# Loading the modulation and norm vectors during the last chunk pair, and turning the state behind tile 0's output product

### What does this kernel compute?

```python
h  = x * (1 + sc1) + sh1
z  = h @ w_in
A  = RWKV-7 time mixing, chunk after chunk, with a state per head   # new_wkv_prompt is its last state
B  = forgetting attention (the sample sequences read 4096 cached positions from 256 pages)
mixed = sigmoid(gate_a) * (A @ w_up_a) + sigmoid(gate_b) * (B @ w_up_b)
x1 = layer_norm(DN_ALPHA * x + g1 * (mixed @ w_o), ln1_g, ln1_b)
h2 = x1 * (1 + sc2) + sh2
...
# PEER: per token 8 heads, each picks 16 of 16384 experts and reads a row of u_tab and one of v_tab
act = gelu(einsum('td,thkd->thk', h2, u_tab[idx]))
ffn = einsum('thk,thkd->td', gate * act, v_tab[idx])
y  = layer_norm(DN_ALPHA * x1 + g2 * ffn, ln2_g, ln2_b)
```

### Which lines change?

The buffers `bc` and `ln` are dropped, and five rows of the buffer `mix` hold their contents; `mix` lives longer for that, and so do `state` and `vm`. SyncE issues the five broadcast loads (512 KB each, as they land in all 128 partitions) in its loop over gate rows, at q = 10, behind a wait for the last value turn that reads `mix`. TensorE's turn of the state and its last fold of the value sums stand behind the four parts of tile 0's output product, in fixed banks 0 and 1, which the deviation products of the second group take next. ScalarE takes both results behind the phase end, and SyncE stores the state behind the loads of the rows and keys.

```diff
@@ psum_jobs
-    ring("state", f"vt{NG - 1}")
-
     for u in range(4):
         fixed((4, 5, 7, 3)[u], f"wo0_{u}_0")
+    fixed(0, "state")
+    fixed(1, f"vt{NG - 1}")
     for c in range(NC):
         fixed((0, 1, 2, 6)[c], f"dev1_{c}")
@@ SyncE
                 if q in (6, 10):
                     late_weights({6: "u0A0", 10: "u0A1"}[q])
+                if q == 10:
+                    full(sp, f"vw{NCH}")
+                    sp.wait_ge(mod_out[0], 4 * 64)
+                    sp.wait_ge(mod_out[1], 4 * 64)
+                    load(bc[:, 0, :], scratch_m[8:9, 0:D].to_broadcast([P, D]), x2_in)
+                    load(bc[:, 2, :], scratch_m[8:9, 2 * D:3 * D].to_broadcast([P, D]), an_in)
+                    load(ln[:, 1, :], ln1_b.to_broadcast([P, D]), an_in)
+                    load(ln[:, 0, :], ln1_g.to_broadcast([P, D]), an_in)
+                    load(bc[:, 1, :], scratch_m[8:9, D:2 * D].to_broadcast([P, D]), an_in)
...
-            read(sp, "state")
-            store(new_wkv_prompt.rearrange("l o h i j -> i (l o h) j"),
-                  buf("xt")[0:64, :].rearrange("i (h j) -> i h j", h=H))
...
             sp.wait_ge(phase_end, 3 * (CHAIN + 1))
-            sp.wait_ge(mod_out[0], 4 * 64)
-            sp.wait_ge(mod_out[1], 4 * 64)
-            load(bc[:, 0, :], scratch_m[8:9, 0:D].to_broadcast([P, D]), x2_in)
             x_rows(0)
-            load(bc[:, 2, :], scratch_m[8:9, 2 * D:3 * D].to_broadcast([P, D]), an_in)
-            load(ln[:, 1, :], ln1_b.to_broadcast([P, D]), an_in)
-            load(ln[:, 0, :], ln1_g.to_broadcast([P, D]), an_in)
-            load(bc[:, 1, :], scratch_m[8:9, D:2 * D].to_broadcast([P, D]), an_in)
             load(buf("key_rows")[:, 0:P], peer_keys1.rearrange("l n c -> (l n) c"), key_in)
             load(buf("key_rows")[:, P:2 * P], peer_keys2.rearrange("l n c -> (l n) c"), key_in)
             load(buf("const_d"), consts[:, CONST_D:CONST_COLS], blocks_in)
+            read(sp, "state")
+            store(new_wkv_prompt.rearrange("l o h i j -> i (l o h) j"),
+                  buf("xt")[0:64, :].rearrange("i (h j) -> i h j", h=H))
             sp.wait_ge(stored, OUTPUTS[0])
@@ TensorE
-            pe.wait_ge(state_ready, NCH + 1)
-            o = begin("state")
-            ...
-            channels(NG - 1)
             end_phase(pe, CHAIN)
...
             pe.wait_ge(mixed_ready, 1)
             pe.wait_ge(first_wo_in, 128)
             for u in range(4):
                 first_out(u, 0)
+            pe.wait_ge(state_ready, NCH + 1)
+            o = begin("state")
+            for c in range(NC):
+                ins = turn(o[0:64, P * c:P * (c + 1)], state[:, c, :])
+            end(ins, "state")
+            channels(NG - 1)
             for c in range(NC):
                 deviation(1, c)
@@ ScalarE
             sums_done(7)
-            take("state", buf("xt")[0:64, :], bank("state")[0:64, :])
-            channels(NG - 1)
             end_phase(act, CHAIN)

             full(act, f"rs0_{NC - 1}")
             link(fn(inv_norm[:, 0:1], eps[:, 1:2], ACT.Sqrt))
+            take("state", buf("xt")[0:64, :], bank("state")[0:64, :])
+            channels(NG - 1)
```

More of the change, by code:

```diff
@@ L188 @@
     ("wring0", 4096, LOAD, PRE), ("wring1", 4096, LOAD, PRE), ("wlate0", 2048, CHAIN, LATE), ("wlate1", 2048, CHAIN, LATE),
-    ("mix_r", NC * TT, PROJ, NORM), ("mix", (MS - NC) * TT, PROJ, CHAIN), ("prev", MS * TT, PROJ, PROJ), ("z9", MS * 9, PROJ, FOX),
+    ("mix_r", NC * TT, PROJ, NORM), ("mix", (MS - NC) * TT, PROJ, LATE), ("prev", MS * TT, PROJ, PROJ), ("z9", MS * 9, PROJ, FOX),
     ("shift_out", 512, FOX, SAMPLE),
@@ L202 @@
     ("wkv", 2048, PRE, OUT), ("wkv_tmp", 2048, CHAIN, OUT), ("gate", NC * TT, SAMPLE, NORM), ("lam", NC * NCH, PRE, CHAIN),
-    ("vm", 2 * W, CHAIN, CHAIN),
+    ("vm", 2 * W, CHAIN, NORM),
     ("g", 2 * H * P, CHAIN, CHAIN), ("bkn", 2 * NC * P, CHAIN, CHAIN), ("uv", 3 * W, CHAIN, CHAIN),
     ("inv", 2 * NC * C, CHAIN, CHAIN), ("inv_t", 2 * NC * C, CHAIN, CHAIN), ("y", 2 * NC * C, CHAIN, CHAIN),
-    ("xt", 2 * NC * C, CHAIN, OUT), ("r_sb", NC * C, CHAIN, CHAIN), ("state", NC * C, CHAIN, CHAIN),
+    ("xt", 2 * NC * C, CHAIN, OUT), ("r_sb", NC * C, CHAIN, CHAIN), ("state", NC * C, CHAIN, NORM),
     ("o_t", NC * TT, CHAIN, LATE),
     ("mixed", KD * SPAN, CHAIN, LATE), ("sg", 3 * SPAN, CHAIN, LATE),
-    ("x2", D, NORM, LATE), ("bc", 3 * D, NORM, LATE), ("bmod", 2 * 512, SAMPLE, PRE), ("an_rows", 2 * P, SAMPLE, PRE),
-    ("ln", 2 * D, NORM, LATE), ("x1", NT * D, NORM, LATE), ("h2", 5 * D, NORM, LATE),
+    ("x2", D, NORM, LATE), ("bmod", 2 * 512, SAMPLE, PRE), ("an_rows", 2 * P, SAMPLE, PRE),
+    ("x1", NT * D, NORM, LATE), ("h2", 5 * D, NORM, LATE),
     ("key_t", 2 * P, NORM, LATE), ("key_rows", 2 * P, NORM, LATE),
@@ L534, in hybrid_step @@
         scratch_g = nc.dram_tensor("scratch_gates", (P, 16, TT), F32, kind="Internal").ap()
-        bc, ln, x2 = blocks("bc", 3), blocks("ln", 2), buf("x2")
+        bc = buf("mix")[:, 0:3 * D].rearrange("p (k d) -> p k d", k=3)
+        ln = buf("mix")[:, 3 * D:5 * D].rearrange("p (k d) -> p k d", k=2)
+        x2 = buf("x2")
         x1, h2, h2_t = blocks("x1", NT), blocks("h2", 5), mixed
@@ L951, in _ @@
                     sp.wait_ge(h2_ready, 2 * NT)
-                    load(buf("bc")[0:8, :], scratch_m[0:8, 0:3 * D], sample_mods_in)
+                    load(buf("mix")[0:8, 0:3 * D], scratch_m[0:8, 0:3 * D], sample_mods_in)
                     sp.wait_ge(h2_ready, 2 * NT + 1)
@@ L1587, in _ @@
                     early(gp, 3 * LEVELS + 3 * e2 + 2)
-            pe.wait_ge(state_ready, NCH + 1)
-            o = begin("state")
-            for c in range(NC):
-                ins = turn(o[0:64, P * c:P * (c + 1)], state[:, c, :])
-            end(ins, "state")
-            channels(NG - 1)
             end_phase(pe, CHAIN)
```

### Where does the old version spend its time?

How to read it: one execution, slowest core, us unless ns; L and a number is a source line. 1 busy time by engine, 2 the same in 40 slices (tenths; PEclk the granted TensorE clock), 3 DMA queues, 4 the chain that set the end, 5 groups by cost and what they waited for, 6 DMA issues and landing times.

```text
span 2306.0 us, 30565 instructions
## 1 busy us (share of the span) xinstructions
PE 1945.0 (84%) x10462; PEld 797.1 (35%) x10462; DVE 1593.5 (69%) x3657; ACT 312.4 (14%) x675; POOL 1278.4 (55%) x1562
## 2 busy tenths in 40 slices
PE   5999999897989888889889689998777777777677
PEld 4444445533445676423333123332111111111111
DVE  2898799765655379567667876666687776767752
ACT  1112333431121112111000101000000000000000
POOL 1343233223544235666667666667677777777774
PEclk7999999888999999999999999999999999999999
DMA  9786777697787649999999999999999999999997
GB/s 319 270 284 214 236 248 266 219 350 251 273 304 245 225 152 378 405 407 406 402 402 404 389 390 405 402 399 401 408 402 408 402 399 409 396 409 397 410 409 293
DMA packets 264737, 794.75 MB, mean 345 GB/s; under 512 B 33344, under 2 KB 64868, under 8 KB 264072
## 3 DMA queue, kind: packets, MB, share of 16 engines
q0 software_dynamic: 191008, 680.63, 77.3%
q1 hardware_dynamic: 73592, 112.32, 14.0%
HBM read 781.66 MB, written 11.17 MB: 344 GB/s over the span
## 4 chain that ended last, share of the span: by engine, by line
PE 34%; DMA 32%; POOL 16%; issue 9%; DVE 7%; ACT 1%; SPq 0%; PEld 0%; POOLq 0%; PEldq 0%; DVEq 0%; ACTq 0%
DMA arena<-in_peer_v,arena 25%; POOL arena L1030 16%; PE banks L1055 12%; PE banks L1730 7%; DMA arena<-in_cache_v 3%; PE banks L1357 3%; PE banks L1233 2%; DMA arena<-in_peer_u,arena 2%; DMA arena<-in_w_ada 2%; PE banks L1240 1%; DVE arena L2243 1%; DVE arena L3021 1%; ACT arena L1800 1%; DVE arena L2248 1%; PE banks L1061 1%
## 5 line engine op out<-in xcount | busy, mean ns | idle before, releaser
L1730 PE MATMUL banks<-arena 128*32 128x512 f32 x2048 | 928.0, 605 | 248.5 <-DMA arena<-in_peer_v,arena 243.1
L3021 DVE CUSTOM_DVE_ANT_0 arena<-arena,banks 128x1024 f32<-128x1024 f32 x496 | 603.8, 1218 | 360.3 <-DMA arena<-in_peer_u,arena 356.8
L1030 POOL DMA_INDIRECT arena<-in_peer_v,arena x520 | 498.4, 958 | 269.3 <-PE banks L1730 141.3
L1030 POOL DMA_INDIRECT arena<-in_peer_u,arena x520 | 495.6, 953 | 200.4 <-issue 151.9
L1730 PEld LDWEIGHTS banks<-arena 128*32 128x32 f32 x2048 | 181.9, 109 | 910.3 <-DMA arena<-in_peer_v,arena 518.0
L1055 PE MATMUL banks<-arena 128*128 128x128 f32 (+6 forms) x1352 | 350.0, 416 | 9.0 <-DMA arena<-in_peer_wq 3.0
L1800 ACT ACTIVATE arena<-banks 128x512 f32<-128x512 f32 (+12 forms) x360 | 153.9, 428 | 1090.6 <-PE banks L1762 344.0
L1006 POOL DMA_DIRECT2D arena<-in_cache_k x256 | 137.4, 537 | 285.9 <-DVE arena L2248 186.7
L1055 PEld LDWEIGHTS banks<-arena 128*128 128x128 f32 (+1 forms) x1352 | 215.9, 194 | 148.2 <-issue 130.8
L1006 POOL DMA_DIRECT2D arena<-in_cache_v x256 | 137.8, 538 | 213.9 <-PE banks L1357 161.3
L2243 DVE TENSOR_TENSOR arena<-arena 128x512 f32<-128x512 f32 x256 | 174.2, 681 | 18.3 <-DMA arena<-scratch_queries 16.5
(11 more groups left out here) (312 smaller groups left out, 1631.5 us busy)
## 6 DMA issues: line engine op xcount, KB each, us to landing
arena<-in_cache_k POOLq DMA_DIRECT2D x256, 256.0 KB, 3.4
arena<-in_cache_v POOLq DMA_DIRECT2D x256, 256.0 KB, 4.4
arena<-in_w_ada SPq DMA_DIRECT2D x12, 2048.0 KB, 14.0
arena<-in_w_in SPq DMA_DIRECT2D x10, 2048.0 KB, 12.1
arena<-in_peer_wq SPq DMA_DIRECT2D x16, 1024.0 KB, 17.3
arena<-in_peer_u,arena POOLq DMA_INDIRECT x520, 10.7
arena<-in_peer_v,arena POOLq DMA_INDIRECT x520, 10.6
scratch_gates<-arena SPq DMA_DIRECT2D x16, 256.0 KB, 3.6
```

Of the source, the lines that this page charges most:

```text
L1030: nc.gpsimd.indirect_dma_start(gathered[:, j, :], None, tables[kind[0]][:, :], OFF(ap=index, axis=0)).then_inc(row_in[j], 16)
L1730: ins = mm(acc[u][32 * j:32 * (j + 1), :], spread[:, n % 2, b, :], gathered_row(("v", t, x))[:, 512 * u:512 * (u + 1)], start=x < 4, stop= ...
L3021: release(nc.vector.tensor_tensor_reduce(out=row, in0=row, in1=h2[:, t, :] if x < WIDE_AT else h2_wide, scale=1.0, scalar=0.0, op0=MUL, op ...
```

### How fast was the old version?

| | |
|---|---|
| measured, median of 3 | 2308.14 us |
| the profiled execution | 2307.67 us |
| its span | 2306.0 us |
| TensorE, VectorE, ScalarE, GpSimd busy | 84%, 69%, 14%, 55% |
| last chunk ends on VectorE | about 798.4 us |
| tile 0's output product on TensorE | from 801.37 us |
| first gather of expert rows | 845.08 us |

### What was predicted before the run?

TensorE's order was taken to set the time where the change acts. The terms 0 + 0.3 + 1, less some chance of the clock, gave about +0.7 us: 2308.8 us, between 2304.5 and 2313.

### Faster or slower?

New time over old: 1.0025, so close to no change.

Over 20 runs each, the kernel takes 2310.18 us after the change (2303.72 to 2314.94) and 2304.24 us before (2298.29 to 2310.58). The ratio is 1.0025 with a 95% interval of 1.0016 to 1.0034, so the change costs between 4 and 8 us. The median of before is here that of the longer series, not of the three runs told above.

The account below looks back on a forecast made before the run.

Parts of the forecast that it names:

- moving the turn and the fold off the path wins nothing, as TensorE does the same work in another order: Output product starts some 2.3 us earlier, 2.3 us of work follows it; deviation products same time or 0.5 us later.
- VectorE's earlier norm and GpSimd's earlier folding don't shorten the chain: Tile 0: VectorE's first norm comes 2 to 4 us earlier, but the turn of tile 0 still waits for TensorE.
- the product meets the same stretch at the lower clock: First matmuls of the output product run at granted clock 0.50 again; avoiding it would win about 1.7 us.
- the early loads cost TensorE 0 to 2 us, say 1: While value pages stream in, five early loads delay pages and gate rows, costing TensorE 0 to 2 us, say 1.

Follow-up runs that it names:

- the plain rows: Against the kernel before: five added early loads of 512 KB bring different prompt rows; turn, fold and real loads unchanged; 2311.62 us, ratio 1.0034.

### Why was the prediction right or wrong?

The prediction was 2308.8 us within 2304.5 to 2313, reckoned as 0.7 us over before, with three chances in four for a change within 0.2%. The measured 2310.18 us lies in the range, but the measured change of 0.25% (0.16 to 0.34%) is one of the slower kind, which had been given 0.13. That the time came so near is luck in good part: the forecast was counted from 2308.14 us, the median of three runs of before, and the median of 20 runs is 2304.24. This start, 3.9 us too high, made up for most of a cost that was forecast 5.2 us too low (0.7 instead of 5.9). The prediction was right on what the change doesn't bring and wrong in the size of what it costs.

**Main cause.** The five early loads, 2.6 MB (five of 512 KB), are issued while the last value pages stream into a ring of eight buffers, and share the DMA engines with them. The median page takes 6.7 us from issue to landing instead of 4.3, TensorE's weight loads wait 9.8 us for pages instead of 3.1, and in the traces the last chunk pair takes 57.27 us instead of 52.15. With the early loads alone the kernel took 2310.96 us against 2303.35 (ratio 1.0040, 1.0025 to 1.0055), with the pair at 56.72 us. With the whole change but the loads issued some 40 us later, behind the last page, it took 2304.89 us (1.0006, 0.9995 to 1.0018), with the pair at 53.19 us. With five loads of other rows of the same size at the early place, and the turn, the fold and the real loads where they were before, it took 2311.62 us (1.0034, 1.0021 to 1.0047), with the pair at 57.69 us, so it is not what is loaded or how. Nor is it the new place of the five vectors in the buffer `mix`: the kernel with the later loads has it too. In the two kernels with an early burst and the old turn the loss (5.8 to 12.7 and 4.8 to 10.8 us) may be more than the last pair accounts for (4.6 and 5.5); where the rest would arise stays open.

**Step: moving the turn and the fold off the path wins nothing, as TensorE does the same work in another order.** Right. The product started 2.24 us sooner behind the last chunk (0.69 instead of 2.93), the turn and the fold took their 2.3 us behind it, and the first gather came 47.08 us behind the last chunk instead of 46.64. The forecast was no gain or a loss of up to 0.5 us; the traces say a loss of 0.44. The deviation products took 2.28 us instead of 1.95 in all three traces with the moved fold, and 1.94 to 1.95 in the others, which fits the forecast wait for the emptied bank. Moved alone, turn and fold gave 2306.68 us (1.0014, 1.0002 to 1.0026), 0.5 to 6 us over before. That may be more than forecast; its trace has the last pair at 52.74 us and doesn't show where a cost would lie, so this stays open.

**Step: VectorE's earlier norm and GpSimd's earlier folding don't shorten the chain.** Right. Before, the second half of the first norm met GpSimd's multiply of the vectors (817.22 us, 2.35 us long) and its scalar_tensor_tensor took 2.63 us. After the change, GpSimd is done at 814.79 us and the same instruction takes 0.69 us. Counted from the last chunk, the statistics of the norm are there 4.0 us earlier, as forecast (2 to 4), but its last scaling starts only 1.7 us earlier (21.70 instead of 23.38): VectorE waits 2.77 us for a root that ScalarE takes at 828.16 us, behind its reads of the deviation products. The turn of tile 0 still waits for TensorE's product for tile 1, and nothing is won by it.

**Step: the product meets the same stretch at the lower clock.** Right for the profiled run after the change: the granted clock is 0.50, which is 1.2 GHz, in its windows from 808 to 811 us, and the product takes 15.70 us (15.56 before). With the turn moved and the loads in their old place the clock stayed at 1.00 (2.4 GHz) and the product took 14.09 us. That is 1.6 us less, close to the 1.7 us that the prediction gave for it. With the turn moved and the loads behind the last pages, where TensorE has the same order, the product took 15.77 us at 0.50 again. The Trainium skill says in "TensorE: Matmul & The Clock Gate", Part 1 ("What's actually happening"), that the count of slow matmuls varies from run to run of one kernel. The six traces here are of six kernels, with 14.09 us in one and 15.56 to 15.77 in five: they fit this and can't show it.

**Step: the early loads cost TensorE 0 to 2 us, say 1.** This is the step that failed. The mechanism was named, with a page load that took 7.50 us before the change, where the median page took 4.3, but the term was a guess, with no sum of bytes behind it. The traces give 5.1 us with the change, 4.6 with the early loads alone and 5.5 with the plain rows. Without a burst it is 0.6 us (turn and fold alone) and 1.0 (loads behind the last pages), so a single trace is good to about 1 us. An estimate that was missing can be made from the windows of before: they move 329 GB/s from 751 to 761 us and 252 from 761 to 771, and the fullest windows of the trace move about 400. That leaves room for some 0.7 and 1.5 MB, 2.2 MB in twenty microseconds, for a burst of 2.6 MB. The 0.4 MB too much are 1 us at 400 GB/s, and that would be the cost if the pages could wait for twenty microseconds. They can't: before, a buffer of the ring that is free at 755.6 us is wanted again, filled, at 762.5, some 7 us later. If instead the pages had stood behind the whole burst, it would have cost 2.6 MB at 400 GB/s, 6.5 us. The measured 4.6 to 5.5 us lie between, nearer the second. This is an estimate that no run here tests.

The gate rows of the same queue landed in 10.3 us instead of 3.2, behind the burst; ScalarE waited 2.3 us for them in all instead of 1.5 (3.9 with the early loads alone, 2.7 with the plain rows), and none of them stands on the chain of waits, so the profile gives them no part in the loss. The Trainium skill says in "DMA: Bandwidth & Descriptors", section "Queues, rings and completion order", that each DMA engine takes turns between the queues that have work for it. The traces agree in that the pages, which GpSimd asks for, slow from 4.3 to 6.7 us beside SyncE's burst, though they stand in another queue.

### What carries over to other kernels?

A load that is moved earlier is free only if its bytes fit beside what streams there. Add up the GB/s of the windows at the new place and compare the room with the burst, over the time in which the stream's next buffer is wanted and not over a longer one. Here a burst of 2.6 MB met some 7 us of slack and came back as a wait of about 5 us on the path. And before work is moved to shorten a wait of one engine, see whether the engine that does the work is the one that sets the end: here the same products stood before and behind, and the order among them gave nothing. A third point is the start of the forecast: here three runs gave a median 3.9 us above that of twenty, which is more than half of the effect.

### What did the runs show that was not expected?

A broadcast of one row of 4 KB to 128 partitions held up the loads beside it here no more than 128 different rows did: the last pair took 56.72 us beside the one and 57.69 beside the other, and the median page 6.7 and 7.1 us.

Two kernels with the same order on TensorE around the output product differed in its clock. Both have the turn and the fold behind the product; one issues the five loads behind the phase end, the other behind the last pages. TensorE was about equally thin ahead of the product: busy for 0.94 us of the two microseconds that begin some 3.6 us ahead of it, and idle for 1.21 us just before it, in both. Yet the first ran the product wholly at 2.4 GHz in 14.09 us, and the second began it at 1.2 GHz and took 15.77. It is one trace of each, so what decides it stays open.
